# The sums of squares of every norm, added on GpSimd in a program of its own instead of on VectorE

## What was changed

GpSimd gets a program that walks the same units and does every `add_square`, in the same order; VectorE's calls of it are taken out. Where a sum begins, GpSimd also waits for the five steps of the norm before (`rstd_steps`), as `acc` is one buffer for all. ScalarE and TensorE are as they were.

```diff
+        @block.gpsimd
+        def _(pool):
+            def add_square(i, k, b):
+                j = SUM(i, k)
+                acc, sq = g.n.acc[:, 0:NT[b]], g.n.sq[:, j % 2, 0:NT[b]]
+                pool.wait_ge(s["squared"], j + 1)
+                if k == 0:
+                    wait(pool, s["rstd_steps"], 5 * i)
+                    pool.tensor_copy(acc, sq).then_inc(s["summed"], 1)
+                else:
+                    pool.wait_ge(s["summed"], j)
+                    pool.tensor_tensor(acc, acc, sq, ALU.add).then_inc(s["summed"], 1)
+
+            for k in range(KD):
+                add_square(norms[0].sum1, k, norms[0].blk)
+            for u in units:
+                if u.kind == "W":
+                    add_square(plan.norm[2 * u.layer, u.blk].sum0, u.i, u.blk)
+                elif u.kind == "D" and u.i == PAIRS - 1:
+                    for q in range(4):
+                        add_square(plan.norm[2 * u.layer + 1, u.blk].sum0, 4 * u.j + q, u.blk)
+                for t in u.tags:
+                    if t[0] == "sumx" or (t[0] == "post" and norms[t[1]].pre is not None):
+                        for k in range(*t[2:]):
+                            add_square(norms[t[1]].sum1, k, norms[t[1]].blk)
...
@@ block.vector
-            def add_square(i, k, b):
...
-                elif u.kind == "W":
-                    add_square(plan.norm[2 * u.layer, b].sum0, u.i, b)
...
-                        if u.i == PAIRS - 1 and q:
-                            add_square(N.sum0, m - 1, b)
-                    if u.i == PAIRS - 1:
-                        add_square(N.sum0, 4 * u.j + 3, b)
-
-            def sumx(n, k0, k1):
-                for k in range(k0, k1):
-                    add_square(norms[n].sum1, k, norms[n].blk)
...
-                if N.pre is not None:
-                    for k in range(k0, k1):
-                        add_square(N.sum1, k, b)
...
-            sumx(0, 0, KD)
```

More of the change, by code:

```diff
@@ L1396, in evict @@
                 elif u.kind == "D":
-                    N = plan.norm[2 * u.layer + 1, b]
                     for q, grp in enumerate(u.groups):
@@ L1827, in sh @@
                 ins.then_inc(s["half_yn"], 1)
-            steps = {"sumx": sumx, "rstd": rstd, "post": post, "pre": pre, "mg1": mgates, "mg2": mgates, "mg3": mgates,
+            steps = {"rstd": rstd, "post": post, "pre": pre, "mg1": mgates, "mg2": mgates, "mg3": mgates,
                      "mg4": mgates, "ma": ma, "mb": mb, "md": md, "me": me, "lg": lgate, "la1": la1, "la2": la2, "la3": la3,
```

## What the kernel has to compute

```python
def rms_norm(x, g):
    y = x * lax.rsqrt(jnp.mean(x * x, axis=-1, keepdims=True) + EPS)
    return y * g

def swiglu(x, w_gate, w_up, w_down):
    h = jax.nn.silu(jnp.einsum('bsd,df->bsf', x, w_gate)) * jnp.einsum('bsd,df->bsf', x, w_up)
    return jnp.einsum('bsf,fd->bsd', h, w_down)

for i in range(DEPTH):                         # DEPTH = 2: an mLSTM layer, then a GLA layer
    h = rms_norm(x, g_pre_mix[i])
    mix = mlstm_mixer(h, ...) if i % 2 == 0 else gla_mixer(h, ...)    # projections, mixer, w_out
    x = x + rms_norm(mix, g_post_mix[i])
    h = rms_norm(x, g_pre_ffn[i])
    x = x + rms_norm(swiglu(h, w_gate, w_up, w_down), g_post_ffn[i])
```

## Where the time went without the edit

| What | Value |
|---|---|
| time, median of 3 runs | 2768.99 us (2760.65 to 2770.28) |
| the profiled execution's own time | 2773.79 us |
| its span in the trace | 2771.7 us |
| mean granted TensorE clock | 0.986 of full speed |
| TensorE, products busy | 2652.2 us (96%) |
| VectorE busy | 1489.8 us (54%) |
| ScalarE busy | 1020.4 us (37%) |
| GpSimd busy | 0.2 us, 4 instructions |
| chain that ended last, by engine | PE 83%, DVE 9%, ACT 4%, issue 2%, DMA 2% |

### Profiler output for the unedited kernel

The page is one execution under the profiler, slowest core; times in us unless marked ns, Lnnn a source line. Parts: engine busy times, 40 slices in busy tenths (PEclk is TensorE's granted clock), DMA queues, the critical chain, the costliest instruction groups (busy, mean ns, idle before and its releaser), DMA issues.

```text
span 2771.7 us, 38345 instructions
## 1 busy us (share of the span) xinstructions
PE 2652.2 (96%) x16042; PEld 2392.2 (86%) x16042; DVE 1489.8 (54%) x2286; ACT 1020.4 (37%) x1455; POOL 0.2 (0%) x4
## 2 busy tenths in 40 slices
PE   5999999999999999999999999999999989999996
PEld 3889998877987998789999987998886979999996
DVE  4534455555367663356655676326766377444435
ACT  3443344542334332344433343325343243222222
POOL 0000000000000000000000000000000000000000
PEclk9999999999999999999999999999999999999998
DMA  4455445435323332442332333344225433322222
GB/s 159 140 162 156 129 144 157 132 114 173 126 84 127 106 120 100 153 146 74 106 104 69 115 110 121 125 134 139 90 91 182 133 110 126 111 83 85 77 84 84
DMA packets 181728, 331.25 MB, mean 120 GB/s; under 512 B 19477, under 2 KB 98965, under 8 KB 181557
## 3 DMA queue, kind: packets, MB, share of 16 engines
q1 hardware_dynamic: 181556, 328.81, 36.8%
HBM read 272.48 MB, written 56.28 MB: 119 GB/s over the span
## 4 chain that ended last, share of the span: by engine, by line
PE 83%; DVE 9%; ACT 4%; issue 2%; DMA 2%; SPq 0%; ACTq 0%; DVEq 0%
PE ps L813 75%; PE ps L967 2%; ACT w_hi L1079 1%; DMA w_stage<-w_down_in 1%; DVE Y L1439 1%; DVE n_xs L1442 1%; DVE w_lo L1363 1%; DVE evicted L1391 1%; ACT hid_hi L1136 1%; DVE n_normed L1458 1%; PE ps L908 1%; PE ps L901 1%; PE ps L1042 1%; PE ps L902 1%; PE ps L993 0%
## 5 line engine op out<-in xcount | busy, mean ns | idle before, releaser
L813 PE MATMUL ps<-HH,w_lo 128*128 128x288 f32 (+1 forms) x3696 | 1026.0, 332 | 10.1 <-DVE HL L1454 7.4
L813 PE MATMUL ps<-HH,w_hi 128*128 128x288 f32 (+1 forms) x3696 | 1012.1, 328 | 0.0
L813 PE MATMUL ps<-HL,w_hi 128*128 128x288 f32 (+1 forms) x3696 | 1012.1, 328 | 0.0
L813 PEld LDWEIGHTS ps<-HH,w_lo 128*128 128x128 f32 x3696 | 632.3, 189 | 74.3 <-issue 17.9
L1363 DVE TENSOR_TENSOR w_lo<-w_stage,w_hi 128x1024 fp32r<-128x1024 f32 x396 | 483.8, 1222 | 358.4 <-ACT w_hi L1079 357.5
L813 PEld LDWEIGHTS ps<-HL,w_hi 128*128 128x128 f32 x3696 | 631.1, 189 | 49.5
L813 PEld LDWEIGHTS ps<-HH,w_hi 128*128 128x128 f32 x3696 | 631.2, 189 | 47.3
L1079 ACT ACTIVATE w_hi<-w_stage 128x1024 fp32r<-128x1024 f32 x396 | 416.2, 1052 | 474.9 <-PE ps L813 347.4
L813 PE MATMUL ps<-hid_hi,w_lo 128*128 128x288 f32 (+1 forms) x1056 | 300.8, 340 | 37.9 <-DVE Y L1407 18.0
L1407 DVE TENSOR_TENSOR Y<-ps,Y 128x512 f32<-128x512 f32 (+1 forms) x320 | 227.5, 721 | 153.8 <-PE ps L813 153.0
L813 PE MATMUL ps<-hid_lo,w_hi 128*128 128x288 f32 (+1 forms) x1056 | 293.0, 332 | 0.0
(11 more groups left out here) (191 smaller groups left out, 1618.2 us busy)
## 6 DMA issues: line engine op xcount, KB each, us to landing
w_stage<-w_in_in SPq DMA_DIRECT2D x100, 512.0 KB, 3.7
w_stage<-w_gate_in SPq DMA_DIRECT2D x88, 512.0 KB, 3.5
w_stage<-w_up_in SPq DMA_DIRECT2D x88, 512.0 KB, 3.6
w_stage<-w_down_in SPq DMA_DIRECT2D x88, 512.0 KB, 3.6
w_stage<-w_out_in SPq DMA_DIRECT2D x32, 512.0 KB, 4.1
proj_scratch<-evicted SPq DMA_DIRECT2D x48, 288.0 KB, 2.2
proj_scratch<-evicted SPq DMA_DIRECT2D x48, 256.0 KB, 2.1
x_scratch<-n_xs SPq DMA_DIRECT2D x3, 2304.0 KB, 9.3
```

Of the source, the lines that this page charges most:

```text
L813: mm = pe.matmul(ps[:, grp.bank + t, 0:W], wsl(w, k), x[:, k, t * W:(t + 1) * W], start=(q == 0 and m == 0), stop=(q == len(ks) - 1 and m ...
```

## Measured

New time over old: 1.0066, so slower.

| What | Before | After |
|---|---|---|
| time, median of 5 runs | 2768.99 us (2760.65 to 2771.48) | 2785.79 us (2783.20 to 2787.10) |
| ratio to before, 95% interval | | 1.0066 [1.0047, 1.0086] |
| the profiled execution's own time, its span | 2773.79, 2771.7 us | 2783.53, 2781.4 us |
| VectorE busy | 1489.8 us | 1432.6 us |
| GpSimd busy | 0.2 us | 182.0 us |

The kernel became slower by 16.8 us by the medians, 13 to 24 us by the interval. The two profiled executions lie 9.7 us apart.

What follows compares the result with a forecast made beforehand. The prediction took TensorE to bound the kernel, busy 2652.2 of 2771.7 us. Its sum was 2769 - 8 (adds ahead of evictions) + 4 (adds at start and end) = 2765 us, range 2751 to 2782.

Steps and rivals of the forecast that it cites:

- 8 us gained: Norms beside dense units: moving VectorE's adds from ahead of evictions saves 1.6 us in about five places, some 8 us.
- 4 us lost: Start and end of the kernel: TensorE waits for the last add, and GpSimd's possibly slower adds cost 4 us for both.
- The way to the other side: Overlapping GpSimd and VectorE slow each other, square buffers free late, ScalarE evicts late: 10 us lost, 2783 us; chance 0.12.
- only its idle time can be won: Whole kernel: TensorE is busy 2652.2 of 2771.7 us, so a change can win only its idle time.

## Afterwards

### Why the prediction was wrong

Forecast was 2765 us, from 8 us gained and 4 us lost; the time is 2785.79 us against 2768.99. **The main cause is that GpSimd's adds, which run beside the other engines' work in the middle of the kernel, slow that work.** Scratch adds on GpSimd, at the same moments and read by no engine, cost 12.0 us alone (2778.18 against 2766.14 us without them). The two ends of the kernel cost 5.3 us more (2785.79 us against 2780.52 with the first and the last sum back on VectorE). The 8 us of gain did not come: with the adds of the middle left out on every engine, 2.5 us were gained, within noise. The missing 5.5 us of gain, the 12.0 us that the sum did not hold and 1.3 us more at the ends than forecast make 19 of the 21 us between forecast and measurement.

The traces show one way to the 12.0 us: GpSimd's adds stretch VectorE's low parts of the weights (2.23 us instead of 1.23 beside an add), the evictions come late, and TensorE idled 67.8 instead of 61.7 us in the middle. That is about half. The rest goes with a lower granted clock of TensorE: 0.9856 as the mean of the 9 runs with the scratch adds, 0.9887 in the 12 without.

- *An add on VectorE stands ahead of an eviction; taking 1.6 us from some five such places gives back 8 us.* This step failed. With the adds of the middle left out on every engine the ratio to before is 0.9992 [0.9979, 1.0004], a gain of 5.8 us at most. VectorE works in order, and the step behind the adds, the low part of a weight tile, needs the high part that ScalarE makes behind the squares of the same norm. VectorE's wait for it grew from 357.5 to 512.8 us: the adds had stood in a gap that stays when they go. The trace of before showed an add ahead of an eviction, but not what VectorE would wait for without it; ScalarE's order would have shown that.
- *Two chains are bare, the start and the end, where TensorE waits for the last add; 4 us for both.* The mechanism was right and the size near: 5.3 us by the medians; in the traces the first mean is 3.9 us later and the wait for the last 0.7 us longer. A GpSimd add takes 1.43 us on 576 elements where VectorE's took 0.76, 1.9 times. The Trainium skill, GPSIMD Engine Reference, "3.1 Elementwise — side-by-side cycle accounting", has 1.96 for a longer tile; the trace nearly agrees.
- *The way to the other side: the two engines slow each other where they overlap, 10 us lost and nothing gained, 2783 us.* This is the larger failure, of 12.0 us: the sum put these collisions at nothing and kept them as a rival (slower by over 0.5%: 0.12). They came, nearly at the rival's time, but that nearness is partly luck, as its path was wrong. The squares' buffers did come free later (ScalarE waited for them 6.4 us instead of 1.5), yet ScalarE's evictions were hardly late: TensorE waited for them 6.3 us before and after, and 8.2 us with the scratch adds against 6.5 without. It was VectorE's low part, up to 2.36 us instead of 1.23, and with it the down projection's evictions queued behind it, for which TensorE waited 30.5 instead of 26.0 us.
- *TensorE is busy nearly throughout, so only its idle time can be won.* Idle time was not all that moved. TensorE's granted clock, which the sum left out, was lower in the kernels in which GpSimd adds (0.9855 to 0.9863 in the mean, against 0.9883 and 0.9887).
- The Trainium skill, SBUF — State Buffer, the practical consequences under "Who interferes with whom", states that a VectorE instruction with two SBUF inputs contends with a GpSimd instruction that reads SBUF. The trace agrees: low parts (two SBUF inputs) beside an add took 2.2 us, while VectorE's evictions, with one input in PSUM, kept their mean of 0.755 us on 576 elements (0.756 before), and one on 512 elements that lay wholly beside an add took its usual 0.68 us. By that rule the collision could have been foreseen before any run, though not its price.
- A rival fell: that GpSimd's longer adds ahead of the middle's means are the cost. With those put back on VectorE as well as the ends, the kernel took 2782.86 us, not less than the 2780.52 us without that. TensorE's waits for sums did shrink by 5 us; it then idled elsewhere, 68.6 us in the middle against 69.6.

What stays open: in the traces TensorE idles 5.1 to 7.8 us more in the middle in after, the first mean is 3.9 to 4.1 us later, and the wait for the last is 0.7 us longer, 10 to 13 us of the 16.8. The lower mean clock is of the size of the rest (0.9862 in after against 0.9883, some 4 to 6 us by estimate). Why the clock is lower where GpSimd adds was not tried apart: the extra waits of TensorE, or GpSimd's work in some other way. Single executions scatter more than this difference, so the traces do not tell. That other operations of VectorE than the low part matter was not tried apart either.

### What to carry to other kernels

Before an operation is moved off an engine, look at what the engine will wait for next: where that is another engine's work which comes behind the same inputs, the freed time turns into a wait. An engine that is idle is not free of charge: 98 adds and 14 copies on GpSimd that no engine reads cost 12 us here, in part because VectorE's two-input operations on SBUF took longer beside them. Where VectorE reads PSUM, its operations kept their time beside GpSimd's; to place such work there is worth trying, and was not tried here. Keep it off chains that start or end the program, where its 1.9-fold length is bare. And compare the granted clock over many runs, not in one trace each.

### What the runs showed of the hardware

GpSimd's copy of 576 elements took 0.67 us by itself and up to 1.27 us beside VectorE, and its add 1.43 and up to 2.48 us: either side can lose. In five pairs in the traces, the operation that began first kept its time and the one that began second was stretched by most of what the first had left. In the trace of after, a low part and an add began 0.02 us apart, and the add took 1.05 us longer than alone:

```profile
1660.07 1.22 DVE L1390 TENSOR_TENSOR w_lo<-w_stage,w_hi 128x1024 fp32r<-128x1024 f32 x1 [1.09 <-ACT w_hi L1079]
1660.09 2.48 POOL L1371 TENSOR_TENSOR n_sum<-n_sum,n_sq 128x576 f32<-128x576 f32 x1 [0.45 <-POOL n_sum L1371]
```

The low part at 2252.02 us began when an add had 1.14 us left, and took 1.00 us longer. VectorE's copy from SBUF to SBUF was stretched as well, from 0.46 to 0.92 us beside a copy of GpSimd (which writes bf16 there) in the kernel with the scratch adds, though it has one input.

The granted clock of TensorE differs between executions in places that the change does not touch. Behind a run of products of 4 x 4, some 3 us long, the large products of the first trace of before came every 0.43 us, and those of after, behind the same run, every 0.24 us:

```profile
145.34 0.63 PE L813 MATMUL ps<-HH,w_hi 128*128 128x512 f32 x1
145.77 0.63 PE L813 MATMUL ps<-HL,w_hi 128*128 128x512 f32 x1
```

```profile
148.71 0.40 PE L813 MATMUL ps<-HH,w_hi 128*128 128x512 f32 x1
148.95 0.40 PE L813 MATMUL ps<-HL,w_hi 128*128 128x512 f32 x1
```

In the stretch from 140 to 160 us the mean granted clock was 0.83 in before and 1.00 in after, with no idle time of TensorE in either: the lower of the two levels (1.2 and 2.4 GHz) for some of the time in the one, the upper throughout in the other.
